# Two places in the order of a two-layer transformer kernel: the scale of the memory rows and the last residual tiles before cross-attention

### Which function is being tuned?

```python
D_MODEL, SEQ, N_MEM, DEPTH = 1024, 512, 256, 2
for l in range(DEPTH):
    x = x + 0.5 * swiglu(rmsnorm(x, g_ffn1[l]), w_ffn1_gu[l], w_ffn1_down[l])
    ...
    y = jnp.concatenate([rmsnorm(y_conv, g_conv_out[l]),
                         rmsnorm(y_att, g_att_out[l])], axis=-1)
    x = x + y @ w_mix_out[l]
    x = x + memory_cross_attention(rmsnorm(x, g_xattn[l]), rmsnorm(mem, g_mem[l]),
                                   w_xq[l], w_xkv[l], w_xo[l])
    x = x + 0.5 * swiglu(rmsnorm(x, g_ffn2[l]), w_ffn2_gu[l], w_ffn2_down[l])
```

### What does the change do?

In the mix block `mem_a` moves from between the projection half of tile 4 and its `close(4, 0)` to behind `close(5, 0)`. In the cross-attention `rest` moves from behind the fifth step of `vals(0)` to behind the thirteenth of the sixteen steps of `keys(0)`, ahead of the barrier: eight steps earlier in the list. The work itself is the same.

```diff
         for m in range(4, 8):
             self.weave(self.flow(half(m, 0)), side)
-            if m == 4:
+            close(m, 0)
+            if m == 5:
                 self.add("mem_a", (s,), "mms", "mpw", "mrow")
-            close(m, 0)
         self.finish(side)
@@
         g = self.flow(keys(0))
         for _ in range(13):
             next(g)
+        self.rest()
         self.add("barrier", (s,))
         self.drain(g)
-        g = self.flow(vals(0))
-        for _ in range(5):
-            next(g)
-        self.rest()
-        self.drain(g)
+        self.drain(self.flow(vals(0)))
```

### What does the profiler show before the change?

How to read it: one execution, slowest core, us unless ns; L and a number is a source line. 1 busy time by engine, 2 the same in 40 slices (tenths; PEclk the granted TensorE clock), 3 DMA queues, 4 the chain that set the end, 5 groups by cost and what they waited for, 6 DMA issues and landing times.

```text
span 2954.3 us, 35859 instructions
## 1 busy us (share of the span) xinstructions
PE 2900.4 (98%) x14832; PEld 2419.6 (82%) x14832; DVE 1619.3 (55%) x2235; ACT 1072.9 (36%) x1668; POOL 387.6 (13%) x262
## 2 busy tenths in 40 slices
PE   7999999999999999999999999999999999999999
PEld 6888888888888888888888889888888788688877
DVE  5554346575455533555346675555533666666774
ACT  4232234444333222322234454332322444444442
POOL 2000111120100001000011120100002311154430
PEclk8999999999999999999999999999999999999999
DMA  3332332233233233332332133232323211121211
GB/s 125 99 100 95 97 82 71 65 122 107 80 99 100 90 100 97 100 94 95 99 85 79 58 109 113 87 108 93 100 89 97 64 58 58 44 87 59 70 58 50
DMA packets 301361, 257.20 MB, mean 87 GB/s; under 512 B 10871, under 2 KB 299536, under 8 KB 301200
## 3 DMA queue, kind: packets, MB, share of 16 engines
q1 hardware_dynamic: 300880, 254.90, 27.9%
q0 software_dynamic: 320, 0.03, 0.0%
HBM read 252.79 MB, written 2.10 MB: 86 GB/s over the span
## 4 chain that ended last, share of the span: by engine, by line
PE 92%; DVE 5%; ACT 1%; issue 1%; POOL 1%; SPq 0%; DMA 0%; POOLq 0%; DVEq 0%; ACTq 0%
PE PS L1464 28%; PE PS L1466 28%; PE PS L1465 28%; PE PS L1706 2%; PE PS L1470 2%; DVE WL L2175 1%; PE PS L1711 1%; PE PS L1553 1%; PE PS L1662 1%; POOL SC L2697 0%; DVE AF L2587 0%; PE PS L1712 0%; POOL SC L2689 0%; DVE SM L2505 0%; DVE PS L2437 0%
## 5 line engine op out<-in xcount | busy, mean ns | idle before, releaser
L2175 DVE TENSOR_TENSOR WL<-RAW,WH 128x1024 fp32r<-128x1024 f32 x480 | 619.4, 1297 | 573.6 <-ACT WH L1819 573.2
L1464 PE MATMUL PS<-XH,WL 128*128 128x512 f32 x2256 | 900.9, 399 | 9.1 <-issue 8.9
L1466 PE MATMUL PS<-XH,WH 128*128 128x512 f32 x2256 | 882.8, 391 | 0.0
L1465 PE MATMUL PS<-XL,WH 128*128 128x512 f32 x2256 | 881.8, 391 | 0.0
L1819 ACT ACTIVATE WH<-RAW 128x1024 fp32r<-128x1024 f32 x448 | 465.4, 1044 | 1026.9 <-PE PS L1466 1012.9
L1464 PEld LDWEIGHTS PS<-XH,WL 128*128 128x128 f32 x2256 | 425.9, 189 | 91.7 <-issue 9.8
L1466 PEld LDWEIGHTS PS<-XH,WH 128*128 128x128 f32 x2256 | 425.0, 188 | 91.7
L1465 PEld LDWEIGHTS PS<-XL,WH 128*128 128x128 f32 x2256 | 426.2, 189 | 81.3 <-issue 0.5
L1464 PE MATMUL PS<-AR,WL 128*128 128x512 f32 (+1 forms) x1216 | 464.5, 382 | 5.2 <-DVE AR L2374 3.0
L1466 PE MATMUL PS<-AR,WH 128*128 128x512 f32 (+1 forms) x1216 | 460.4, 379 | 0.0
L1465 PE MATMUL PS<-AR,WH 128*128 128x512 f32 (+1 forms) x1216 | 460.0, 378 | 0.0
(11 more groups left out here) (244 smaller groups left out, 3069.5 us busy)
## 6 DMA issues: line engine op xcount, KB each, us to landing
RAW<-in_w_ffn_gu_dram SPq DMA_DIRECT2D x176, 512.0 KB, 3.5
RAW<-in_w_ffn_down_dram SPq DMA_DIRECT2D x80, 512.0 KB, 3.3
RAW<-in_w_mix_in_dram SPq DMA_DIRECT2D x48, 512.0 KB, 3.8
RAW<-in_w_xkv_dram SPq DMA_DIRECT2D x32, 512.0 KB, 3.3
RAW<-in_a_w_in_dram SPq DMA_DIRECT2D x32, 512.0 KB, 4.0
RAW<-in_w_mix_out_dram SPq DMA_DIRECT2D x16, 512.0 KB, 3.4
RAW<-in_w_xq_dram SPq DMA_DIRECT2D x16, 512.0 KB, 3.7
RAW<-in_w_xo_dram SPq DMA_DIRECT2D x16, 512.0 KB, 3.4
```

What stands on the lines that cost most here:

```text
L1464: pe.matmul(o, ll, rh, start=start, stop=False, skip_group_check=skip)
L1465: pe.matmul(o, lh, rl, start=False, stop=False, skip_group_check=skip)
L1466: return pe.matmul(o, lh, rh, start=False, stop=stop, skip_group_check=skip)
L2175: dve.tensor_tensor(l, raw_slot(n), F(h), ALU.subtract).then_inc(sg["wl"].up(n))
```

### What were the times without the change?

| | |
|---|---|
| median of 3 runs | 2957.26 us (2956.08 to 2960.52) |
| the profiled execution: its own time, and its span | 2956.08 us, 2954.3 us |
| mean granted TensorE clock | 0.994 |
| busy: PE, DVE, ACT, POOL | 98%, 55%, 36%, 13% |
| PE in the chain that ended last | 92% |
| PE's waits from 560 to 650 us, this passage in layer 0 | 1.0 us for DVE L2594, 0.8 us for POOL L2689, 0.2 us for DVE L2185 |
| busy from 625 to 635 us, of 10 us: PE, DVE, ACT, POOL | 10.00, 9.93, 5.58, 5.65 |

### What did the forecast say?

TensorE was taken to bound this passage, so only its waits counted: 5.6 us for the memory rows plus 5.6 us for the residual tiles, about 11 us. Expected 2968 us, between 2960 and 2972; faster 5%, same 17%, slower 78%.

### Did it help?

Slower: a run takes 0.55% more time than it did.

The kernel takes 2972.09 us in the median of 4 runs (2970.99 to 2977.74), against 2957.30 us before (2956.08 to 2960.52). It is 14.8 us slower by these medians. The ratio is 1.0055, with a 95% interval from 1.0043 to 1.0067, which stands for 16.3 us (12.7 to 19.8); the median of all 25 executions on record of the kernel after, 2973.57 us, lies 16.3 us above 2957.30. The profiled execution took 2973.21 us with a span of 2971.4 us, 17.1 us more than the profiled one of before; the mean granted clock is 0.991 instead of 0.994.

A forecast was written before the change was run, and what follows sets the result against it.

The forecast's parts named there:

- two waits of TensorE in each layer: Both moves each add a TensorE wait per layer in this passage, making the kernel slower; slower given 78%.
- The memory rows: First move: mean starts about 3.6 us later against 0.9 us slack; TensorE idles some 2.8 us a layer, 5.6 in all.
- The residual tiles: Second move: query unit's split falls behind tile 7's squares on ScalarE; 4.2 us wait, net 2.8 us a layer, 5.6 in all.
- 1.4 us saved: Second move, layer 0: waits for `XL` (0.2 us) and the sum of squares (0.8 us) vanish, about 1.4 us with restarts.
- the sum: Both moves' idle time over two layers, 5.6 us each, about 11 us or 0.4% in all.
- The range: Whole kernel between 2960 and 2972 us, with 2968 us expected.

### Why was the prediction wrong?

- **That it would get slower, through two waits of TensorE in each layer: right.** Each of the moves made the kernel slower by itself, and both waits stand in the profile where they were forecast. The main cause of the measured 14.8 us is these waits, 2.6 us twice and 4.3 and 4.0 us, and the fall of TensorE's granted clock from 1.00 to 0.50 in the second wait of each layer.
- **The memory rows: right in size.** The forecast was that the scale of the memory rows, put behind the close of tile 5, comes about 3.6 us later, uses up a slack of 0.9 us and leaves TensorE idle for 2.8 us a layer. The mean started 3.5 us later and TensorE was idle for 2.61 us in each layer. With this move alone the kernel took 8.3 us more, not 5.6. In its profiled execution, the slowest of seven, the clock fell behind the wait and cost 1.7 us a layer more; that the clock made up the rest in the other executions as well is not shown.
- **The residual tiles: the wait right in size, its reason only in part.** The forecast was a wait of 4.2 us for the second query unit, less 1.4 us saved, because the unit's split falls behind the last tiles in ScalarE's order. The waits were 4.3 and 4.0 us. With the split put back ahead of these tiles on ScalarE, and the residual sums still early on VectorE, 1.8 and 1.6 us of waiting remained, which VectorE's order makes. Not all of the 2.5 us in between is ScalarE's: the eviction of the keys, 0.69 us on VectorE, changed places with the unit's low part in that run, so that about 1.8 us is an estimate of ScalarE's share (2.5 less 0.7). That ScalarE and VectorE run their queues strictly in order is what the Trainium skill states in TensorE: Matmul & The Clock Gate, in the row on queue depth of its first table; the trace agrees, with ScalarE idle for 4.34 us ahead of tile 6 while the split stood behind it.
- **The step that failed: the sum took the matmuls behind the waits at full clock.** It counted the idle time alone, 2 x 2.8 us and 2 x 2.8 us, and had no term for the clock. In the profile after, the granted clock fell to 0.50 during the wait of 4.3 us and stayed there until about 6 us behind its end; 512-column matmuls started 0.43 us apart instead of 0.23. With the second move alone and 12 more matmuls put into the wait of each layer, the idle part shrank to 1.6 us, the clock stayed at 1.00, and the passage from the memory rows' transposes to the sum of squares took 3.0 us more than before instead of 5.8 us in the kernel after. So the forecast's 2.8 us a layer is about what the wait costs at full clock, and the clock adds up to 2.8 us a layer (5.8 less 3.0). Without the clock the terms come to 2 x 2.6 + 2 x 3.0 = 11.2 us, which is the sum of the forecast. The Trainium skill describes such a case in TensorE: Matmul & The Clock Gate, section HAM oscillation: in a kernel whose matmul engine waits for a transfer ahead of every tile, the next tile starts at 1.2 GHz. The trace agrees for the waits of 4.3 and 4.0 us of the kernel after, with 0.50 granted behind both.
- **The size of the clock's term differs from run to run.** Behind the same wait of 2.61 us the clock fell in both layers of one execution (1.7 us lost in each) and in neither of another; with the second move alone it was low for 6.8 us behind the wait of 4.3 us in one layer, and for 3.4 us behind that of 4.0 us in the other layer of the same execution. The kernel after spread from 2970.1 to 2980.0 us over 25 executions. These two passages are not the only reason: the kernel before, which has no such waits in them, spread from 2952.1 to 2960.4 us over 24, and in its profile, too, the clock falls to 0.50 in later places, near 2306, 2341, 2634 and 2873 us. In the profile of the kernel after, waits and passages add up to 2 x 2.6 + 5.8 + 5.8 = 16.8 us, beside 17.1 us of span. That these agree so well is partly luck, as the rest of the kernel differs from execution to execution: with the first move alone the same count gives 8.6 beside 12.5 us of span, with the second alone 9.8 beside 7.8. The medians of the timed runs differ by 14.8 us.
- **The range** ended at 2972 us, at the edge of the result (2972.09 us, and 2973.6 in the median of 25 executions): it allowed for errors in the waits, and for nothing behind them.

With the second move alone and the residual sums kept early, but the making of the tiles' high and low parts and squares put behind the last step of the keys, the kernel took 2957.08 us against 2955.97 us of before. The slowdown of the second move is thus a matter of what `rest` was put ahead of. What sets whether the clock falls behind a wait of 2.6 us was not tried and stays open.

### What carries over to other kernels?

In a kernel whose bound engine is busy all the time, moving work earlier in a shared list can move something else later on every engine that runs that list: follow the first thing that comes behind it, here the split of a weight unit in ScalarE's order. Price a new wait of TensorE of some microseconds at its idle time and at the matmuls behind it at half clock, 1.6 to 2.8 us here, and widen the range for a fall that comes in some executions only.

### What did the runs show of the hardware that was not expected?

The granted clock fell not only in the long wait. Behind a wait of 2.61 us it fell to 0.50 after TensorE had already begun its transposes again (601.24; the clock near 602.2), and stayed low for about 3.4 us. With 1.4 to 1.8 us of idle time, in the runs with filling matmuls and with the later high and low parts, it stayed at 1.00 in this passage.

This is no limit below which a wait is safe. In the profile of the kernel before, further on, the clock fell behind waits of only 1.0 us (TensorE began again at 2306.82) and 1.3 us (2632.85), and with the second move alone it stayed at 1.00 behind a wait of 3.7 us (2884.85), behind which it was at 0.50 in the profiles of the five other kernels. So the length of a wait alone does not tell whether the clock falls. Stretches of 1 us of the kernel before:

```profile
2306.00:2307.00 1.00, 0.17 (x1) 0.18 (x2) 1.00 (x4) 0.00 (x0) 0.08 (x1) 0.97 1.00 292
2307.00:2308.00 1.00, 1.00 (x5) 1.00 (x5) 1.00 (x2) 0.00 (x0) 1.00 (x1) 0.50 0.55 159
...
2633.00:2634.00 1.00, 1.00 (x9) 1.00 (x10) 0.06 (x1) 0.00 (x0) 1.00 (x1) 1.00 0.35 105
2634.00:2635.00 1.00, 1.00 (x5) 0.77 (x5) 0.10 (x1) 0.26 (x1) 1.00 (x2) 0.81 0.00 0
2635.00:2636.00 1.00, 1.00 (x4) 0.81 (x3) 0.00 (x0) 0.80 (x1) 1.00 (x1) 0.50 0.00 0
```

And 24 more matmuls made a kernel faster by 4.1 us.
